# Feed-forward products of a two-block model as 2x2 block products with seven multiplications

**Trace summary.** How to read it: one execution, slowest core, us unless ns; L and a number is a source line. 1 busy time by engine, 2 the same in 40 slices (tenths; PEclk the granted TensorE clock), 3 DMA queues, 4 the chain that set the end, 5 groups by cost and what they waited for, 6 DMA issues and landing times.

```text
span 2958.9 us, 37326 instructions
## 1 busy us (share of the span) xinstructions
PE 2916.4 (99%) x14666; PEld 2400.4 (81%) x14666; DVE 1600.1 (54%) x1747; ACT 703.6 (24%) x1005; POOL 1013.2 (34%) x468
## 2 busy tenths in 40 slices
PE   8999999989999999999999999999999999999999
PEld 6888888878888888888888766778888888888887
DVE  7666567666565155425648566655742324142545
ACT  5555523332211001000234344432210000000121
POOL 3111111113444444444445211123444434444433
PEclk9999999999999999999999999999999999999999
DMA  3011001011111111111112100012111111111111
GB/s 124 24 32 33 29 29 36 29 72 32 54 50 43 50 50 50 50 43 63 43 57 99 38 22 16 29 35 87 56 50 50 41 52 45 55 41 52 59 59 74
DMA packets 43442, 144.51 MB, mean 49 GB/s; under 512 B 5696, under 2 KB 6464, under 8 KB 43072
## 3 DMA queue, kind: packets, MB, share of 16 engines
q1 hardware_dynamic: 39008, 128.83, 13.8%
q10 hardware_dynamic: 4320, 14.09, 1.2%
HBM read 132.05 MB, written 8.49 MB: 47 GB/s over the span
## 4 chain that ended last, share of the span: by engine, by line
PE 94%; DVE 4%; ACT 1%; issue 1%; DMA 0%; SPq 0%; ACTq 0%; DVEq 0%
PE ps L639 25%; PE ps L641 25%; PE ps L640 25%; PE ps L903 2%; PE ps L809 2%; PE ps L723 1%; PE ps L710 1%; PE ps L1057 1%; PE ps L1067 1%; PE ps L1081 1%; PE ps L796 1%; PE ps L782 1%; PE ps L785 1%; PE ps L937 1%; PE ps L730 1%
## 5 line engine op out<-in xcount | busy, mean ns | idle before, releaser
L639 PE MATMUL ps<-a_hi,w_hi 128*128 128x512 f32 x2400 | 967.2, 403 | 11.0 <-POOL w_lo L594 10.1
L589 POOL TENSOR_TENSOR w_hi<-w_raw,der 128x1024 fp32r<-128x1024 f32 (+2 forms) x221 | 392.4, 1776 | 1623.1 <-PE ps L641 1447.7
L641 PE MATMUL ps<-a_hi,w_lo 128*128 128x512 f32 x2400 | 941.7, 392 | 0.0
L640 PE MATMUL ps<-a_lo,w_hi 128*128 128x512 f32 x2400 | 940.6, 392 | 0.0
L594 POOL TENSOR_TENSOR w_lo<-w_raw,w_hi 128x1024 fp32r<-128x1024 f32 (+2 forms) x238 | 616.9, 2592 | 298.6 <-ACT w_hi L1896 217.4
L639 PEld LDWEIGHTS ps<-a_hi,w_hi 128*128 128x128 f32 x2400 | 455.1, 190 | 98.5 <-issue 11.9
L641 PEld LDWEIGHTS ps<-a_hi,w_lo 128*128 128x128 f32 x2400 | 453.8, 189 | 97.1
L640 PEld LDWEIGHTS ps<-a_lo,w_hi 128*128 128x128 f32 x2400 | 455.3, 190 | 85.5 <-issue 0.2
L641 PE MATMUL ps<-b_hi,w_lo 128*128 128x512 f32 x992 | 385.9, 389 | 0.0
L640 PE MATMUL ps<-b_lo,w_hi 128*128 128x512 f32 x992 | 385.9, 389 | 0.0
L639 PE MATMUL ps<-b_hi,w_hi 128*128 128x512 f32 x992 | 385.9, 389 | 0.0
(11 more groups left out here) (282 smaller groups left out, 3150.7 us busy)
## 6 DMA issues: line engine op xcount, KB each, us to landing
w_raw<-in_w_mix SPq DMA_DIRECT2D x54, 512.0 KB, 3.5
w_raw<-in_w_gu SPq DMA_DIRECT2D x44, 512.0 KB, 3.5
w_raw<-in_w_f SPq DMA_DIRECT2D x40, 512.0 KB, 3.5
w_raw<-in_w_f SPq DMA_DIRECT2D x32, 384.0 KB, 3.0
w_raw<-in_w_ple SPq DMA_DIRECT2D x20, 512.0 KB, 3.5
w_raw<-in_w_dn SPq DMA_DIRECT2D x16, 512.0 KB, 3.5
x<-in_x SPq DMA_DIRECT2D x8, 512.0 KB, 7.6
w_raw<-in_w_out SPq DMA_DIRECT2D x16, 256.0 KB, 2.6
```

Of the source, the lines that this page charges most:

```text
L589: nc.gpsimd.tensor_tensor(w_hi[:, s, 0:cols[s]], w_raw[:, s, 0:cols[s]], zero.to_broadcast([P, cols[s]]), ALU.add).then_inc(w_hi_done, 1)
L639: mm(ps[:, bank, :], wh, hi[:, k, cols], start=(k == 0), stop=False)
L640: mm(ps[:, bank, :], wh, lo[:, k, cols], start=False, stop=False)
L641: last = mm(ps[:, bank, :], wl, hi[:, k, cols], start=False, stop=(k == nk - 1))
```

**Timings so far.**

| what | value |
|---|---|
| time, median of 3 runs | 2960.25 us (2960.22 to 2960.6) |
| span of the profiled execution (its time in the runs above: 2960.22 to 2960.6 us) | 2958.9 us |
| TensorE busy | 2916.4 us (99%), 14666 matmuls |
| VectorE busy | 1600.1 us (54%), 1747 instructions |
| ScalarE busy | 703.6 us (24%), 1005 instructions |
| GpSimd busy | 1013.2 us (34%), 468 instructions |
| moved by DMA | 144.51 MB, mean 49 GB/s |
| share of TensorE in the chain that ended last | 94% |

**Task.**

```
def conv_glu(h, w_gate, w_up, conv_w, conv_b, w_down):      # D_FF = 2816
    a = h @ w_gate
    u = h @ w_up
    ap = jnp.pad(a, ((0, 0), (1, 1), (0, 0)))
    c = conv_b
    for j in range(3):
        c = c + ap[:, j:j + S] * conv_w[j]
    return (jax.nn.gelu(c, approximate=False) * u) @ w_down

x = x + conv_glu(rmsnorm(x, norm_ffn_g), ...)               # block 1
f = jnp.square(jax.nn.relu(rms_norm(h, norm2_g) @ w_ff1))   # block 2, D_FF_2 = 4096
h = h + f @ w_ff2
```

**Change tried.** Two units (gate and up of one hidden tile in block 1, two hidden tiles in block 2) are now taken as a pair. The weights of a pair are a 2x2 matrix of blocks (A11, A12 of the first unit, A21, A22 of the second; each 128 outputs by 512 inputs), and the activations one of B11, B12, B21, B22 (512 inputs by 512 tokens). With

```diff
-GROUPS1 = (8, 8, 6)
-GROUPS2 = (8, 6, 6, 6, 6)
+NB = 2
+G1 = FT // NB
+G2 = FT2 // NB
...
+E_A11, E_S1, E_S2, E_A12, E_S4, E_S3, E_A22 = range(7)
+B_OF = ("B11", "T1", "T2", "B21", "B22", "T3", "T4")
+BANK = (0, 2, 1, 0, 3, 4, 1)
+BANK_FIRST = (0, 4, 1, 6, 5, 0, 1)
+PRE = 3
+KORD = (0, 4, 1, 5, 2, 6, 3, 7)
...
+SLOTS = {0: (1, 3, 0, 2), 1: (0, 1, 2, 3)}
...
+                for q in range(ff.n_pairs):
+                    n = ff.pair0 + q
+                    g = q // ff.pairs
+                    loads = n + 1
+                    loaded(2, loads)
+                    loaded(3, loads)
+                    if n:
+                        pool.wait_ge(e_lo, (ff.entry(q - 1, E_S4) if q else FF1.entry(FF1.n_pairs - 1, E_S4)) + 1)
+                    tt(asum[:, :], quarter[2], quarter[3], ALU.add).then_inc(s_ready, 1)
+                    loaded(0, first_loads(ff, q))
+                    pool.wait_ge(s_ready, 4 * n + 1)
+                    tt(quarter[2], quarter[0], quarter[2], ALU.subtract).then_inc(s_ready, 1)
+                    if q == 0:
+                        sums_of_squares(q0, KT - 2)
+                    low(ff.entry(q, E_A11), quarter[0])
+                    low(ff.entry(q, E_S1), asum[:, :])
+                    pool.wait_ge(e_lo, ff.entry(q, E_S1) + 1)
+                    tt(asum[:, :], asum[:, :], quarter[0], ALU.subtract).then_inc(s_ready, 1)
+                    if q == 0:
+                        sums_of_squares(q0, KT - 1)
+                    low(ff.entry(q, E_S2), asum[:, :])
+                    if q % ff.pairs == 0 and g:
+                        for c in range(4):
+                            low(ff.down_entry(g - 1, c), quarter[0] if c % 2 else chunk[:, :])
+                    low(ff.entry(q, E_A12), quarter[1])
+                    pool.wait_ge(e_lo, ff.entry(q, E_S2) + 1)
+                    tt(asum[:, :], quarter[1], asum[:, :], ALU.subtract).then_inc(s_ready, 1)
+                    low(ff.entry(q, E_S4), asum[:, :])
+                    low(ff.entry(q, E_S3), quarter[2])
+                    low(ff.entry(q, E_A22), quarter[3])
+                for c in range(4):
+                    low(ff.down_entry(ff.groups - 1, c), quarter[0] if c % 2 else chunk[:, :])
...
-            def down_loop(u0, n, f):
-                for hf in range(2):
-                    for k in range(n - 1):
-                        if hf == 0:
-                            pe.wait_ge(f_lo, f - n + k + 1)
-                        k_step(u0, hf, k, 0, b_hi, b_lo, n)
-                pe.wait_ge(f_lo, f)
-                for hf in range(2):
-                    k_step(u0, hf, n - 1, 0, b_hi, b_lo, n)
-                for hf in range(2):
-                    for k in range(n):
-                        k_step(u0 + 1, hf, k, 1, b_hi, b_lo, n, 2 + hf)
-                gemm_loop(u0, KT, b_hi, b_lo, n, first=1)
...
+            def product_step(ff, of, slots, q, i, j, bank, start, stop, done):
+                r = slots[(ff.entry(q, i) - ff.entry0) % 4]
+                w = slice(j * P, (j + 1) * P)
+                wh, wl = ring(w_hi, r)[:, w], ring(w_lo, r)[:, w]
+                hi, lo = of.block(B_OF[i], j, 0), of.block(B_OF[i], j, 1)
+                mm(ps[:, bank, :], wh, hi, start=start, stop=False, skip_group_check=True)
+                mm(ps[:, bank, :], wh, lo, start=False, stop=False, skip_group_check=True)
+                last = mm(ps[:, bank, :], wl, hi, start=False, stop=stop, skip_group_check=True)
+                if done:
+                    last.then_inc(f_full, 1)
+            def product(ff, of, slots, q, i, banks_):
+                n = ff.pair0 + q
+                pe.wait_ge(e_lo, ff.entry(q, i) + 1)
+                if banks_ is BANK_FIRST:
+                    if i == 5:
+                        pe.wait_ge(p1_out, n + 1)
+                    if i == 6:
+                        pe.wait_ge(f_read, 7 * n + 2)
+                elif i == 3:
+                    pe.wait_ge(p1_out, n + 1)
+                elif i == 6:
+                    pe.wait_ge(f_read, 7 * n + 1)
+                elif q == 1 and i in (0, 1):
+                    if i:
+                        pe.wait_ge(rstd_ready, 5 if ff.pair0 else 2)
+                    pe.wait_ge(f_read, 7 * (n - 1) + 6)
+                else:
+                    pe.wait_ge(f_read, 7 * (n - 1) + (3, 2, 7, 0, 4, 6)[i])
+                more = i == 3 and banks_ is BANK
+                for j in range(KPAIR):
+                    product_step(ff, of, slots, q, i, j, banks_[i], j == 0 and not more, j == KPAIR - 1 and i != 0,
+                                 j == KPAIR - 1)
+            def downward(ff, of, slots, g):
+                for c in range(4):
+                    r = slots[(ff.down_entry(g, c) - ff.entry0) % 4]
+                    pe.wait_ge(e_lo, ff.down_entry(g, c) + 1)
+                    for t in range(2):
+                        for hf in range(2):
+                            n = 2 * KT * (ff.group0 + g) + 4 * c + 2 * t + hf
+                            bank = 5 + n % 3
+                            if n >= 3:
+                                pe.wait_ge(x_add, n - 2)
+                            cols = slice(hf * HALF, (hf + 1) * HALF)
+                            for k in range(NB):
+                                if c == 0 and t == 0 and hf == 0:
+                                    pe.wait_ge(hid_lo, NB * (ff.group0 + g) + k + 1)
+                                w = slice((NB * t + k) * P, (NB * t + k + 1) * P)
+                                wh, wl = ring(w_hi, r)[:, w], ring(w_lo, r)[:, w]
+                                hi, lo = of.hidden[0][k][:, cols], of.hidden[1][k][:, cols]
+                                mm(ps[:, bank, :], wh, hi, start=(k == 0), stop=False)
+                                mm(ps[:, bank, :], wh, lo, start=False, stop=False)
+                                last = mm(ps[:, bank, :], wl, hi, start=False, stop=(k == NB - 1))
+                            last.then_inc(f_full, 1)
+            def feed_forward(ff, of, which, n_stat, ss_count):
+                slots = SLOTS[which]
+                t0 = 3 * KPAIR * which
+                for i in range(4):
+                    pe.wait_ge(e_lo, ff.entry(0, i) + 1)
+                    if i in (0, 2):
+                        pe.wait_ge(acc_free, half_no((U_OUTH, U_OUT2)[which] + KT - 2, i // 2))
+                    for j in range(2):
+                        pe.wait_ge(t_lo, t0 + 3 * j + 3)
+                        product_step(ff, of, slots, 0, i, j, BANK_FIRST[i], j == 0, False, False)
+                for i in range(4):
+                    pe.wait_ge(t_lo, t0 + 9)
+                    product_step(ff, of, slots, 0, i, 2, BANK_FIRST[i], False, False, False)
+                pe.wait_ge(ss_ready, ss_count)
+                st_sums(ss, one, 1)
+                for i in range(4):
+                    pe.wait_ge(t_lo, t0 + 12)
+                    product_step(ff, of, slots, 0, i, 3, BANK_FIRST[i], False, True, True)
+                    if i == 1:
+                        pe.wait_ge(acc_free, half_no((U_OUTH, U_OUT2)[which] + KT - 1, 1))
+                        st_bcast(n_stat, 1, 2)
+                for i in range(4, 7):
+                    product(ff, of, slots, 0, i, BANK_FIRST)
+                for q in range(1, ff.n_pairs):
+                    g = q // ff.pairs
+                    for i in range(7):
+                        if i == PRE and g and q % ff.pairs == 0:
+                            downward(ff, of, slots, g - 1)
+                        product(ff, of, slots, q, i, BANK)
+                downward(ff, of, slots, ff.groups - 1)
...
+            def staged(of, jj, gain):
+                k, k4 = jj, jj + KPAIR
+                gk, g4 = col(gain, k), col(gain, k4)
+                a, b, st = x[:, k, :], x[:, k4, :], of.stage[jj]
+                step(ts(st[:, 2, :], a[:, HALF:T], gk, None, ALU.mult))
+                step(stt(st[:, 0, :], a[:, 0:HALF], gk, st[:, 2, :], ALU.mult, ALU.subtract))
+                step(stt(st[:, 1, :], b[:, HALF:T], g4, st[:, 0, :], ALU.mult, ALU.add))
+                step(stt(st[:, 2, :], b[:, HALF:T], g4, st[:, 2, :], ALU.mult, ALU.subtract))
+                stt(st[:, 3, :], b[:, 0:HALF], g4, st[:, 1, :], ALU.mult, ALU.subtract).then_inc(t_stage, 1)
+            def lows(of, which, jj, gain):
+                k, k4 = jj, jj + KPAIR
+                t0 = 3 * (KPAIR * which + jj)
+                dve.wait_ge(t_hi, t0 + 1)
+                stt(of.first[jj][1][:, :], x[:, k, 0:HALF], col(gain, k), of.first[jj][0][:, :].bitcast(F32),
+                    ALU.mult, ALU.subtract).then_inc(t_lo, 1)
+                dve.wait_ge(t_hi, t0 + 2)
+                stt(of.lower[jj][1][:, :], x[:, k4, :], col(gain, k4), of.lower[jj][0][:, :].bitcast(F32),
+                    ALU.mult, ALU.subtract).then_inc(t_lo, 1)
+                dve.wait_ge(t_hi, t0 + 3)
```

(132 more changed lines are left out.)

**After the run.** Slower: a run takes 4.6% more time than it did.

The changed kernel takes 3094.97 us (median of four runs, 3093.9 to 3098.93), the one before 2960.23 us: a ratio of 1.0458, 95% interval 1.0443 to 1.0473. It is slower by 134.7 us, where I had said 50 us faster, and outside my range.

The account below looks back on a forecast made before the run. TensorE was taken to bound the feed-forwards, so removing 103 us of matmuls alone gives 2857 us; 2857 + 24 + 17 + 17 + 10 = 2925 us at contended durations, stated as 2910 us for better overlap, range 2878 to 2945.

Parts of the forecast that it names:

- The number of matmuls and their pace: Both feed-forwards: 38 x 12 = 456 matmuls removed at 0.2265 us each, 103 us saved, down products keeping their count.
- about 0.5 us for each of 22 pairs, 10 us: First feed-forward: the chain from product six to the remainder about equals four products' 10.9 us, giving back 10 us.
- GpSimd mostly keeps up: First feed-forward, each pair: GpSimd's eleven operations and load take some 19 us, TensorE 19.0 us; down products give slack.
- My rival for the slower side: GpSimd and VectorE lengthen each other: 4 us more per pair, 38 x 4 = 152 us, about 3010 us; slower 0.06.
- 24 + 17 us: Both feed-forward ends: additions to x make TensorE wait about 12 us, twice; last hidden tile costs about 10 and 7.
- 5.2: Last down products: VectorE's additions, a_lo and sum of squares take 5.2 us per x tile, against TensorE's 2.7 us.
- 17 us: Both feed-forward starts: combinations of x staged, rounded and subtracted after the last addition, about 7 and 10 us.

**Why the prediction was wrong.**

**The main cause.** The change took 456 matmuls, worth 103.3 us, off TensorE, and cost it 238 us in return. About half of that, 114.6 us, was lost in the steady part of the first feed-forward (20 of its 22 pairs), nearly all to one chain: from the sums of a pair's last products through convolution, gelu, two multiplications, rounding and remainder to the hidden tile. After a pair's sixth product TensorE can run only its seventh and the next pair's first three, 10.9 us, before it needs what the chain releases, and the next pair's third needs a PSUM bank whose last sum stands behind the convolution in VectorE's order. The chain took some 15 us from the sixth product's sums. Three edits to this chain alone brought the 3094.97 us down step by step: with the convolution ahead of ScalarE's copy of the next S2, 3046.23; with the multiplication by rstd left out as well, 3001.19; with VectorE's two convolution steps cut to 32 tokens, 2978.09. That is 116.9 us, and most of it is this stretch: 720 us for 2673 matmuls in the changed kernel, 611.9 us for 2674 in the last one, at full clock, where they need 606 us. The remaining 18 us over the kernel before are near what starts and ends cost beyond the 103 us saved (12 us by the losses below).

**What held.** The number of matmuls and their pace: the second feed-forward's steady part ran 2638 matmuls in 600 us, 0.2274 us each, a loss of 2.5 us. There the hidden tile has only maximum, multiplication and a square. GpSimd has fifteen operations for each pair there, eleven for the products and four for the down product, and they do not by themselves stop TensorE. But start and end took back what was saved: the whole second feed-forward lasted 700 us before and 700 us after.

**The step that failed: "about 0.5 us for each of 22 pairs, 10 us" in the first feed-forward.** The steady part, 20 of the 22 pairs, lost 114.6 us, 5.7 us a pair. The prediction put the chain at about the 10.9 us of four products, without a list of its durations and with no wait between its operations. Three things were missing.
- ScalarE's order. Its start of the convolution stood behind a copy that waited for GpSimd's S2 of the next pair, and though its own input was there at 1181.5 us in the pair that was read in detail, it began only after that copy, at 1185.9. VectorE sat idle for 4.2 us before the convolution's next step in that pair, and for 97.2 us in 19 pairs, 5.1 us each. S2 is late because a new quarter of the weights can be loaded only after its place was read (GpSimd was idle for 2.68 us there in that pair, and such a load takes 2.6 us from issue to landing), and S2 is only the fifth GpSimd operation after that. Moving the convolution ahead gave 48.7 us. Cutting the same link at its other end, with the rounded copy of S2 made by GpSimd, gave 30.8 us (3064.14 us), and TensorE then waited for the weights' remainders instead (30.9 us, from 5.9).
- TensorE waited for the chain at three places: the PSUM bank (27.4 us in 20 stops), the copy of the first product (24.7 us in 10) and the hidden tile's remainder (21.1 us in 10), so four stops in two pairs. The prediction had one.
- The clock, which the sum didn't have at all. The steady part idled for 79.4 us in stops of at most 2.7 us and lost 114.6. Its granted clock was 0.97 on the mean, with stretches at 1.2 GHz in place of 2.4, which makes at most 22 us of the difference. The Trainium skill, page "TensorE: Matmul & The Clock Gate", section "What's actually happening", says that the clock falls to 1.2 GHz after TensorE has been idle; the trace agrees in that this stage has 0.97 and the steady part of the second feed-forward, almost without a stop, has 1.00. Leaving out the multiplication, 1.2 us in each of 22 pairs, gave 45.0 us: 26.7 us in shorter waits, at most 13 us in the clock (0.98 to 1.00), the rest outside the stretch that was compared.

**"GpSimd mostly keeps up."** Half right. It was busy for 51% of the steady part (369.83 of 720 us), and with the chain short it did keep up: TensorE's waits for the weights' remainders fell to 4.7 us. My rival for the slower side was that GpSimd and VectorE lengthen each other, 4 us for each of 38 pairs. The size was near, for 20 pairs, but the road was another: in the changed kernel the two convolution steps ran undisturbed (1.29 us each), and of the chain only the second multiplication was long (2.20 us, the first 1.22). The lengthening showed when the convolution was moved beside S2: its steps grew from 1.29 to 1.98 and 2.20 us, and S2 from 1.29 to 2.16 us, which took back part of what the edit gave.

**Ends: "24 + 17 us", for the additions to x and the last hidden tile.** The waits came out near that: 24.5 us for the additions to x (10.5 and 14.0), and 8.1 + 5.4 us for the last hidden tile. But the ends cost 31.3 + 25.7 us, and the stretches behind them 11.9 + 8.0 us, 77 us. Missing were the half clock (0.86 and 0.87 in these windows) and ScalarE's late copies of the embedding (12.4 us). That VectorE's work per x tile was one cause was tried: with the sum of squares on GpSimd and the additions made ahead the kernel took 3070.84 us, 24.1 us less, and 3020.28 us with the convolution ahead besides. One tile of x took 6.1 us of the last down product (48.5 us for eight), where I had 5.2. That this is so near has some luck in it: the remainder of the activations mostly took 1.28 us and not 2.64, and a wait of 1.29 us for ScalarE, which I had not counted, stood ahead of it. How the rest divides between the last hidden tile and the clock was not tried.

**Starts: "17 us".** They cost 18.9 + 11.4 us, at clocks of 0.72 and 0.85, and 7.9 us more in the output projection ahead of the first, where the projection's matmuls waited for VectorE and GpSimd: 38 us. This is read from the trace and was not tried.

Starts and ends, 115 us where I had 58, would have used up the 103 us saved even with a perfect steady part; the steady chain made the kernel 134.7 us slower.

**What to carry to other kernels.**

When a change cuts the matmuls of a stage that is bound by TensorE, write down for each result how many matmuls lie between the last product that feeds it and the first that needs it, and follow what each engine has ahead of the chain's operations in its own order, foreign work included; a sum of durations is a lower bound. Price each stop at its length and add something for the half clock that can follow (here up to 22 us on 79 us of stops), and count a start and an end for each stage. This block scheme did no harm in the steady part where little is done to the product (2.5 us in 600), and still brought nothing there once start and end were counted (700 us before and after); it lost where the output goes through some nine dependent operations with four products of cover.

**What the runs showed of the hardware.**

A VectorE operation beside GpSimd work is not slowed in proportion; it waits. The second convolution step cut to 128x32 (tile view: minimum, median and maximum ns):

```profile
L2042 DVE SCALAR_TENSOR_TENSOR conv<-pad,vec,conv x22: 250/1227/1340, 830.7 to 1451.4; 128x32 f32<-128x32 f32 x22
```

Undisturbed it takes 0.25 us, at the median 1.23 us, about one GpSimd operation of 128x512 (1.29 us). In 21 of the 22 pairs a GpSimd operation was under way when it started, or started with it, and it ended about 0.05 us after that one; only in the last pair this was not so, and it took 0.25 us. One such meeting, VectorE and GpSimd:

```profile
1012.89 1.33 DVE L2042 SCALAR_TENSOR_TENSOR conv<-pad,vec,conv 128x32 f32<-128x32 f32 x1
```

```profile
1012.88 1.28 POOL L835 TENSOR_TENSOR asum<-asum,w_raw 128x512 f32<-128x512 f32 x1
```

In the changed kernel the two multiplications one behind the other, over 1024 elements, took 1.22 us and 2.20 us (minimum and maximum of 19 pairs 1224 and 1227 ns, 2183 and 2211 ns): a GpSimd operation ran for the first 1.1 us of the second one, and it ended about 1.1 us after that. The Trainium skill, page "SBUF — State Buffer", section "SBUF: two separate sides", says that a VectorE operation with two SBUF inputs and a GpSimd operation that reads SBUF exclude each other for the whole instruction. The trace agrees: the 0.98 us more on an operation of 0.25 us are the rest of a neighbour's instruction. For a chain this means that cutting an operation's size gives little where it falls beside GpSimd, and moving it can cost: here 0.7 to 0.9 us for each of the three operations when the convolution came to lie beside S2.

What brought the half clock here was single stops, not their sum. In the steady part of the first feed-forward, from 825 us on, the changed kernel had 24 stops of TensorE of 2.05 to 2.65 us, and 11 of them were followed, within 5 us of their start, by a stretch at 1.2 GHz; its 23 stops of up to 1.5 us were followed by none. With the rounded copy of S2 made by GpSimd there were only 21 stops, all of 1.93 to 3.13 us, and each was followed by such a stretch: 50.4 us of waits in the 720 us and a clock of 0.95, where the changed kernel has 79.4 us and 0.97. With the convolution ahead and the multiplication by rstd left out there were 22 stops of at most 1.3 us between 825 and 1470 us, and the clock stayed full. Behind one of the stops in the changed kernel, of 2.53 us, 8 matmuls took 3.28 us, 0.41 each, in a window of 4 us with a granted clock of 0.59 (870 to 874 us).
